# Moving the last part of a group normalisation to another place in VectorE's program

**Profile.** One profiled execution on the slowest core, in us unless ns is written; L12 is line 12 of the kernel. 1 busy time (PEld: TensorE's weight loads), 2 busy tenths in 40 slices (PEclk: granted clock), 3 DMA queues, 4 the chain that ended last, 5 costly groups with the idle time before them and its releaser, 6 DMA issues.

```text
span 3093.8 us, 48301 instructions
## 1 busy us (share of the span) xinstructions
PE 2799.0 (90%) x20209; PEld 1553.6 (50%) x20438; DVE 1456.9 (47%) x2420; ACT 1165.5 (38%) x2091; POOL 1056.7 (34%) x935
## 2 busy tenths in 40 slices
PE   7889997898997989999888998879999999997997
PEld 3554464574444644445545444544444676763443
DVE  8851603214994533131477564463347554545222
ACT  4222323335783354232577432222225222324321
POOL 3212311111120037623577424567422211322651
PEclk9899997998998999999999999789999999998999
DMA  3633110120131145313000111212112112116322
GB/s 134 121 83 116 49 45 23 40 76 21 45 103 38 59 178 165 111 54 109 19 25 22 71 45 48 68 55 92 48 65 75 63 32 88 37 40 224 113 99 82
DMA packets 122458, 230.56 MB, mean 75 GB/s; under 512 B 15936, under 2 KB 37056, under 8 KB 122240
## 3 DMA queue, kind: packets, MB, share of 16 engines
q1 hardware_dynamic: 101504, 189.70, 19.3%
q10 hardware_dynamic: 20736, 37.76, 3.3%
HBM read 162.79 MB, written 63.44 MB: 73 GB/s over the span
## 4 chain that ended last, share of the span: by engine, by line
PE 56%; DVE 6%; ACT 5%; POOL 3%; issue 2%; DMA 0%; SPq 0%; DVEq 0%; POOLq 0%; ACTq 0%
PE bank L600 39%; PE bank L603 1%; PE bank L2937 1%; PE bank L1927 1%; PE bank L2930 1%; DVE arena L2336 1%; DVE arena L2344 1%; PE bank L2489 1%; PE bank L1909 1%; ACT arena L2315 1%; PE bank L2499 1%; PE bank L2920 1%; POOL arena L2744 1%; PE bank L560 1%; DVE arena L3539 1%
## 5 line engine op out<-in xcount | busy, mean ns | idle before, releaser
L600 PE MATMUL bank<-arena 128*128 128x512 bf16 (+1 forms) x7804 | 1775.7, 384 | 70.9 <-ACT arena L657 16.4
L600 PEld LDWEIGHTS bank<-arena 128*128 128x128 bf16 (+2 forms) x8016 | 784.4, 99 | 1028.0 <-issue 94.2
L631 POOL TENSOR_TENSOR arena<-arena 128x512 bf16<-128x512 f32 (+2 forms) x364 | 485.1, 1355 | 1125.7 <-ACT arena L622 1125.4
L657 ACT ACTIVATE arena<-bank 128x512 f32<-128x512 f32 x144 | 85.4, 593 | 489.3 <-PE bank L600 481.5
L622 ACT ACTIVATE arena<-arena 128x512 bf16<-128x512 f32 (+2 forms) x364 | 204.7, 613 | 3.5 <-DMA arena<-in_dense 3.2
L603 PE MATMUL bank<-arena 128*128 128x256 bf16 (+1 forms) x1152 | 121.8, 269 | 0.0
L2336 DVE TENSOR_SCALAR arena<-arena 128x512 f32<-128x512 f32 x72 | 55.9, 803 | 139.6 <-ACT arena L2301 139.2
L603 PEld LDWEIGHTS bank<-arena 128*128 128x128 bf16 x1152 | 110.4, 98 | 11.3
L852 DVE SCALAR_TENSOR_TENSOR arena<-arena,bank 128x512 f32<-128x512 f32 x80 | 54.5, 685 | 128.9 <-PE bank L600 106.5
L882 POOL TENSOR_TENSOR arena<-arena 128x512 f32<-128x512 f32 x64 | 80.9, 1266 | 61.5 <-DVE arena L850 45.4
L1460 DVE TENSOR_TENSOR arena<-arena 128x16 f32<-128x16 f32 (+9 forms) x182 | 98.6, 542 | 6.4
(11 more groups left out here) (401 smaller groups left out, 3828.4 us busy)
## 6 DMA issues: line engine op xcount, KB each, us to landing
arena<-in_dense SPq DMA_DIRECT2D x356, 256.0 KB, 3.0
gates_first<-arena ACTq DMA_DIRECT2D x72, 256.0 KB, 2.0
arena<-gates_first SPq DMA_DIRECT2D x36, 512.0 KB, 5.1
gates_second<-arena ACTq DMA_DIRECT2D x72, 256.0 KB, 2.1
arena<-gates_second SPq DMA_DIRECT2D x36, 512.0 KB, 4.4
arena<-in_xT SPq DMA_DIRECT2D x16, 512.0 KB, 4.8
y_first<-arena SPq DMA_DIRECT2D x2, 2048.0 KB, 8.4
arena<-y_first SPq DMA_DIRECT2D x8, 512.0 KB, 6.3
```

What stands on the lines that cost most here:

```text
L600: op = e.matmul(out, w[:, a, own, u.m0:u.m0 + u.mw], k.operand(u.src, b, kk, u.n), start=kk + n == 0, stop=kk == u.kt - 1 and n == 2)
L631: e.tensor_tensor(w[:, 1, ks, :], k.staged(t, half), w[:, 0, ks, :], ALU.subtract).then_inc(*k.up("weight_low", i, half))
L657: e.activation(k.gate_out[:, slot, :], ps, ACT.Copy).then_inc(*done)
```

**Starting point.**

- median of 3 runs: 3091.54 us (3084.07 to 3095.07)
- the profiled execution, its own time: 3095.07 us
- its span in the trace: 3093.8 us
- busy share of the span: TensorE matmul, VectorE, ScalarE, GpSimd: 90%, 47%, 38%, 34%
- mean granted clock of TensorE over the span, share of full: 0.955
- stretch 2484 to 2531 us, one block: TensorE busy, VectorE busy, granted clock: 45.57 us, 25.25 us, 1.00
- stretch 2813 to 3093 us, behind the blocks: TensorE busy, granted clock: 246.99 us, 0.94

**Computes.**

```python
def _rwkv7_step(state, inp):
    r_t, w_t, k_t, v_t, kk_t, a_t = inp
    sa = jnp.einsum('bhij,bhj->bhi', state, -kk_t)
    state = (state * w_t[:, :, None, :] + sa[..., None] * (kk_t * a_t)[:, :, None, :]
             + v_t[..., None] * k_t[:, :, None, :])
    y_t = jnp.einsum('bhij,bhj->bhi', state, r_t)
    return state, y_t

def rwkv7_mixer(...):
    ...
    _, ys = lax.scan(_rwkv7_step, state0, (r4, w4, k4, v4, kk, a4))
    y = jnp.moveaxis(ys, 0, 1)
    mean = jnp.mean(y, axis=-1, keepdims=True)
    var = jnp.mean(jnp.square(y - mean), axis=-1, keepdims=True)
    y = ((y - mean) * lax.rsqrt(var + GN_EPS)).reshape(b, s, RW_WIDTH) * ln_g + ln_b
    bonus = jnp.sum(r4 * k4 * r_k, axis=-1, keepdims=True) * v4
    y = y + bonus.reshape(b, s, RW_WIDTH)
    return y.astype(slab.dtype), gate
```

**Patch.** The call of part 2 of the group normalisation on VectorE moves from behind the five levels into the loop over them, behind level 3. The call is written as on the other two engines, for levels 1 and 3; with part 1, at level 1, VectorE has nothing to do. No instruction is added, removed or altered, and the programs of the other engines keep their order.

```diff
@@ -3230,10 +3230,10 @@
                 e.wait_ge(*k.at("rw_tensor", "z", blk, lv, q))
                 e.tensor_tensor(s.Z[:, hs, :], s.Z[:, hs, :], heads(k.bank("r_z", blk, lv, q), 4), ALU.subtract).then_inc(
                     *k.up("rw_vector", "z", blk, lv, q))
+            if lv in (1, 3) and blk:
+                dve_group_norm(k, e, blk - 1, (lv + 1) // 2)
             if lv == 1:
                 yield 3
-        if blk:
-            dve_group_norm(k, e, blk - 1, 2)
         yield 1
         yield 1
         for cc in range(2):
```

**Forecast.** The prediction took the alternating TensorE and VectorE waits of each block's ladder as the bound. Seven delays of 2.45 us, 17.2 us, were added to 3091.5 us, giving 3109 us, between 3102 and 3117; slower 0.94.

**Outcome.** New time over old: 1.0084, so slower.

The changed kernel takes 3114.15 us at the median (3112.01 to 3124.11) against 3092.23 us for the kernel before on the same chip: the ratio is 1.0084 (95% interval 1.0062 to 1.0105), which is 19 to 32 us. The quotient of the two medians alone is 1.0071, inside that interval. The profiled execution took 3122.08 us (span 3120.8 us), one of the longer ones.

A forecast was written before the change was run, and what follows sets the result against it.

The forecast's parts named there:

- the work was free in its old place: Behind level 5, six VectorE instructions take 2.55 us, then VectorE idles 2.43 us; they cost nothing there, leaving gains nothing.
- what the U products (L2961) might gain: If the old place held the U products a little, at most 7 x 0.42 = 3 us gained; matmul order says not.
- the new place is on the path, and its data ready: Between levels 3 and 4, inputs ready ten us earlier; level 4 product delayed 2.45 us per block, 17.2 us in all.
- the sum, 3091.5 + 17 = 3109 us: Whole kernel: the time before plus seven blocks' delay of 2.45 us each, with nothing subtracted for the U products.
- The counter-case: Tail behind the blocks, bounded by independent loads, absorbs the whole delay: about 3092 us; chance of within 0.3% 0.05.

**Why the prediction had the mechanism and missed the size.**

The main cause of the measured outcome: six VectorE instructions, 2.55 us together, were put between two levels of a ladder in which TensorE and VectorE wait for each other. TensorE stands still for 2.40 us in each of seven blocks, 18.0 us more waiting for VectorE in all, and in most of the blocks (seven of seven in one profiled execution, five of seven in another) it then works for some three microseconds at about half its clock, which adds 1.5 us each time, 8 to 11 us. The kernel went from 3092 to 3114 us at the median (ratio 1.0084, interval 1.0062 to 1.0105; timed again 3118 us, ratio 1.0079).

- **That the work was free in its old place was right.** It was said that VectorE idled 2.43 us behind it, so leaving that place gains nothing. In the changed kernel that idle time is 4.91 us, the 2.43 us and the 2.5 us of the work that left. It was also put at nothing, by the order of the dense matmuls, what the U products (L2961) might gain when the work leaves: their weight load waited 0.42 us before, put down to VectorE's multiply, and waits the same 0.42 us in the changed kernel, where the multiply is gone. With the work moved instead to level 2's beginning, another stretch where VectorE idles, the ratio was 0.9995 (0.9983 to 1.0007).
- **That the new place is on the path, and its data ready, was right.** The level 4 product was forecast 2.45 us later per block, 17.2 us in all. Measured: 2.36 us in block 1, and 18.0 us in seven blocks. The extra is from blocks 4 and 5, with gaps of 2.66 and 3.29 us, where some of the VectorE instructions ran longer while a GpSimd instruction ran too (the four affine steps 1.82 us in block 5 against 1.11 us in block 1).
- **The step that failed is the sum, 3091.5 + 17 = 3109 us, which priced TensorE's standstill by its length alone.** Nothing was put down for what TensorE does after it, and no reason for that was given. The granted clock behind the gap was 0.53 over 2.8 us, where it had been 1.00 ahead of it, and a group of 16 products took 0.85 us on the chain of waits and not 0.47. One block of the same program, in another execution, had the same 2.40 us gap without the lowered clock: 48.82 us, against 50.36 us with it and 46.66 us in the kernel before. So this block's cost is 2.2 us of waiting (0.2 us of the gap is made up by a shorter "issue" wait) and 1.5 us of clock, and the second, in five to seven blocks, is the 8 to 11 us that the sum lacked. The sum holds in both profiles, with the stretches of lowered clock counted net of the one that the kernel before has in these blocks (eight against one, and six against one, one of the eight and one of the six behind an "issue" wait): 28.4 us found against 18.0 + 7 x 1.5 = 28.5 us, and 24.1 us against 18.0 + 5 x 1.5 = 25.5 us, less 1.5 us of shorter "issue" waits. The ratio of 1.0084 on 3092 us stands for about 3118 us, just beyond the forecast's upper end of 3117, as is the median of 3117.55 us when timed again; the first median of 3114.15 us alone would lie inside. The forecast ratio was 1.0057, below the interval.
- **That the clock drops because TensorE stands still is shown twice.** With TensorE kept busy by repeated products and VectorE's delay unchanged, the clock was 1.00 in all seven blocks; the kernel took 3109.2 us (ratio 1.0062, 1.0043 to 1.0082), with 5 us of that in new waits of TensorE for "issue", so that its time alone does not set it apart from the changed kernel. With the six instructions cut into three pieces behind levels 2, 3 and 4, TensorE waited 16.3 us more than before, nearly as much, but at most 1.6 us at a time; behind none of these 21 gaps did the clock fall, and the kernel took 3104.5 us (ratio 1.0043, 1.0028 to 1.0059).
- **The counter-case did not occur: that the stretch behind the blocks, where TensorE idles 33 of 280 us, absorbs the delay.** From the end of the seven blocks to the end of the program the kernel before took 292.3 us and the changed one 288.9 us in one execution and 292.1 us in another.

The Trainium skill, "TensorE: Matmul & The Clock Gate", Part 1, says that what the gate watches runs freely, without regard to the kernel's start, so that the number of slow matmuls at the start of one kernel varies from run to run. Behind a gap inside a kernel this case has scatter of the same kind: the same gap of 2.40 us in the same block lowered the clock in one execution and not in another. That the free running is its reason no run here shows. The individual execution stays uncertain: fourteen executions of the changed kernel took from 3111.5 to 3126.4 us.

What stays open: what decides whether a gap of 2.4 us lowers the clock in a given block; in one block a gap of 2.68 us did not. And the repeated products brought "issue" waits of 1.0 to 2.4 us ahead of L3010 in every block, where the other kernels have one of 0.7 to 2.4 us in every second block. What TensorE's sequencer waits for there was not tried.

**What to carry to other kernels.**

Where two engines hand small results back and forth with nothing else queued, put side work of one of them where it idles for the other's long work, and not between two hand-overs, however early its data is ready. Price a new standstill of TensorE twice: its length, and the time behind it at the lower clock, to be read from the granted clock of a nearby stretch; if the work must stand there, cut it into pieces so that no single standstill is long. An unexplained surplus over the moved work's own duration is looked for in the granted clock of short stretches, since the mean over the whole span moved only from 0.955 to 0.952.

**What was not expected of the hardware.**

- A standstill of 2.4 us, in a stretch in which TensorE was otherwise busy at clock 1.00 (9.80 of 10.00 us), brought the clock to about one half for some three microseconds, in twelve of fourteen blocks of two executions. Standstills of 0.5 to 1.6 us, three in each of seven blocks, did so in none.
- Waits of TensorE that no engine causes can do it too. In the kernel before, block 6 has an "issue" wait of 2.43 us that ends at 2744.22, and the 3 us from 2744.00 have a clock of 0.53; in the kernel with three pieces 2.11 us did it, in the changed one 1.88 us. But 2.21 us in the changed kernel did not, nor 2.36 us in the one with the repeated products. This may be one source of the scatter between executions of one kernel; with one or two profiles of each it is not shown.
- 64 more small products per block, put where TensorE had stood idle, were not free: the "issue" waits of TensorE in seven blocks were 9.4 us, against 4.0 to 5.9 us in the five other profiles.
